# A second, token-major load of x and ScalarE row sums in place of squares added up by GpSimd, in a hybrid encoder layer on 8 cores

**Profiler page.** How to read it: one execution, slowest core, us unless ns; L and a number is a source line. 1 busy time by engine, 2 the same in 40 slices (tenths; PEclk the granted TensorE clock), 3 DMA queues, 4 the chain that set the end, 5 groups by cost and what they waited for, 6 DMA issues and landing times. The chain is left out here.

```text
span 538.5 us, 7420 instructions; the slowest of 8 cores (535.4 to 538.5 us)
## 1 busy us (share of the span) xinstructions
PE 484.0 (90%) x2914; PEld 407.0 (76%) x2914; DVE 358.6 (67%) x394; ACT 258.5 (48%) x508; POOL 200.2 (37%) x110
## 2 busy tenths in 40 slices
PE   0979989999999999777787999999997999999986
PEld 0666768888899955433443789999997998999986
DVE  2385739855344449999996667667698778464664
ACT  3775333322113578666554222262665665464644
POOL 0455400000000155658665601024665668333331
PEclk9989989999999999899877999999999999999999
DMA  8937102202031200000000650307776777877721
GB/s 197 253 118 207 40 2 77 86 5 78 1 138 58 84 1 1 0 1 2 0 0 0 190 214 2 119 0 207 270 237 202 232 236 221 269 241 259 253 75 49
DMA packets 17786, 62.23 MB, mean 116 GB/s; under 512 B 2423, under 2 KB 3383, under 8 KB 17496
## 3 DMA queue, kind: packets, MB, share of 16 engines
q1 hardware_dynamic: 17752, 61.77, 36.6%
HBM read 61.10 MB, written 0.66 MB: 115 GB/s over the span
## 5 line engine op out<-in xcount | busy, mean ns | idle before, releaser
L1426 DVE TENSOR_TENSOR wsl<-ring,wsh 128x1024 fp32r<-128x1024 f32 x46 | 71.0, 1549 | 46.0 <-ACT wsh L1179 46.0
L1179 ACT ACTIVATE wsh<-ring 128x1024 fp32r<-128x1024 f32 x69 | 72.7, 1057 | 44.2 <-PE ps L871 44.1
L1336 POOL TENSOR_TENSOR wsl<-ring,wsh 128x1024 fp32r<-128x1024 f32 x23 | 56.5, 2458 | 69.7 <-ACT wsh L1179 69.7
L870 PE MATMUL ps<-xwp,wsh 128*128 128x320 f32 x256 | 68.0, 349 | 5.3 <-POOL wsl L1336 3.9
L870 PE MATMUL ps<-hidp,wsh 128*128 128x320 f32 x256 | 66.6, 346 | 0.6 <-issue 0.6
L1336 POOL TENSOR_TENSOR Y<-Y,prod 128x512 f32<-128x512 f32 (+1 forms) x30 | 52.2, 1752 | 30.3 <-DVE prod L1426 28.9
L524 PE MATMUL ps<-XH,wh 128*128 128x512 f32 (+1 forms) x192 | 51.9, 380 | 12.7 <-ACT wh L1027 12.7
L871 PE MATMUL ps<-xwp,wsl 128*128 128x160 f32 x256 | 60.4, 236 | 0.0
L871 PE MATMUL ps<-hidp,wsl 128*128 128x160 f32 x256 | 60.3, 236 | 0.0
L870 PEld LDWEIGHTS ps<-xwp,wsh 128*128 128x128 f32 x256 | 48.0, 188 | 7.2 <-issue 5.5
L524 PE MATMUL ps<-XL,wh 128*128 128x512 f32 (+1 forms) x192 | 49.6, 368 | 4.0 <-DVE XL L1429 4.0
(11 more groups left out here) (244 smaller groups left out, 1057.3 us busy)
## 6 DMA issues: line engine op xcount, KB each, us to landing
ring<-ring SPq DMA_DIRECT2D x81, 512.0 KB, 4.6
xraw<-xT SPq DMA_DIRECT2D x8, 640.0 KB, 7.7
ring<-wz SPq DMA_DIRECT2D x8, 512.0 KB, 6.5
early<-ring SPq DMA_DIRECT2D x3, 512.0 KB, 5.7
wql<-wql SPq DMA_DIRECT2D x1, 1024.0 KB, 4.9
plew<-plew SPq DMA_DIRECT2D x1, 1024.0 KB, 12.8
fmask<-mask SPq DMA_DIRECT2D x2, 384.0 KB, 12.4
wqb<-wqb SPq DMA_DIRECT2D x1, 768.0 KB, 4.0
```

Of the source, the lines that this page charges most:

```text
L870: mm(out, cols(wsh[i % 3], k, P), moving, start=k0 + k == 0, stop=k0 + k == last)
L1179: fn(wsh[i % 3][:, :], raw_tile(r)[:, :], ACT.Copy).then_inc(ws_hi, 1)
L1336: return G.tensor_tensor(out, a, b, op)
L1426: return V_.tensor_tensor(out, a, b, op)
```

**Timings so far.**

- times of three runs: 542.59, 542.4, 540.84 us (median 542.4)
- span of the profiled execution, slowest core: 538.5 us
- spans of the eight cores: 535.4 to 538.5 us
- TensorE matmul busy: 484.0 us (90%)
- VectorE / ScalarE / GpSimd busy: 358.6 / 258.5 / 200.2 us
- loaded from HBM: 61.10 MB
- first matmul: 12.7 us
- matmuls of the token sums: 2.29 us from 58.99 us
- DMA rate, 12.7 to 35 us / 35 to 44 us: 200 / 189 GB/s

**Reference program.**

```python
def _rmsnorm(x, w):
    x32 = x.astype(F32)
    y = x32 * lax.rsqrt(jnp.mean(x32 * x32, axis=-1, keepdims=True) + EPS)
    return (y * w.astype(F32)).astype(x.dtype)
...
    xn = _rmsnorm(x, attn_norm_w)
    proj = xn @ w_in
    o1 = HY_STREAMS * HY_WIDTH
    o2 = o1 + Q_LORA
    o3 = o2 + KV_LORA
    hy, q_lat, kv_lat, k_rope = proj[..., :o1], proj[..., o1:o2], proj[..., o2:o3], proj[..., o3:]
    y_hy = _hyena(hy, conv_w, conv_b, filt_w1, filt_b1, filt_freq, filt_w2, filt_b2, filt_w3, filt_bias)
    y_mla = _mla(q_lat, kv_lat, k_rope, q_a_norm_w, w_q_b, kv_a_norm_w, w_kv_b, q_norm_w, k_norm_w)
    mix = jnp.concatenate([_rmsnorm(y_hy, hy_out_norm_w), _rmsnorm(y_mla, mla_out_norm_w)], axis=-1)
    x = x + mix @ w_out
    h = _rmsnorm(x, mlp_norm_w) @ w_mlp1
    x = x + jnp.square(jax.nn.relu(h)) @ w_mlp2
```

**Patch.** x is passed a second time, token-major (xtok: ten tiles of 128 tokens x 1024 channels, 512 KB each, 5 more MB to load). ScalarE squares each tile in place and sums it along the free axis, so the mean comes straight from `xsum`; the GpSimd adds and the token sums on TensorE are gone. The x rows get six buffers, and the token tiles five. The two spreads stand later in TensorE's order (after the last step of tile 2, and after the first step of tile 3). The first loads are in another order, with the masks, xo, w3 and the rest behind all token tiles. The fourth weight tile is split before RX is copied, not after; the raw copy of tile 1 no longer waits for hst, since fmask has moved.

```diff
+XRAW, XTOK = 6, 5
...
         qhs, qhr = [at(n, 2 * NH, 7744 + 64 * k) for k, n in enumerate(["qhs", "qhr"])]
         rxot = at("rxot", 2, 7872)
         nmax = at("nmax", 2 + NH, 7904)
+        xsum = at("xsum", TT, 7968)
...
-        sq = [at("sq0", T, C0 + 5120), at("sq1", T, C0 + 5120 + 5152)]
-        xss = at("xss", T, C0 + 5120 + 2 * 5152)
+        xtok = [at(f"xtok{s}", D, a) for s, a in enumerate(
+            (C0, C0 + 20576, C0 + 5120, C0 + 5120 + 5152, C0 + 5120 + 2 * 5152))]
...
-        xraw = [at(f"xraw{s}", T, X0 + 5120 * s) for s in range(3)]
+        xraw = [at(f"xraw{s}", T, a) for s, a in enumerate(
+            [X0 + 5120 * s for s in range(3)] + [C0 + 5120 + 5152 * s for s in range(3)])]
         wkvr = at("wkvr", KD * KVR, X0)
         wkvc = at("wkvc", KD * 2 * KVR, X0 + 5120, F32R)
         kvt = at("kvt", TT * KVR, X0 + 15360)
         sqo = at("sqo", KD * XO, X0)
         raw = [at(f"raw{s}", T, X0 + 5248 + 5120 * s) for s in range(2)]
-        fmask = at("fmask", LAGS, X0 + 15360)
+        fmask = at("fmask", LAGS, X0 + 15488)
...
         prm_in, con_in, filt_in, w3_in, xo_in, rows_in = [sem(n) for n in ("prm_in", "con_in", "filt_in", "w3_in", "xo_in", "rows_in")]
-        x_in = [sem(f"x_in{s}") for s in range(3)]
+        x_in = [sem(f"x_in{s}") for s in range(XRAW)]
         wz_in = [sem(f"wz_in{s}") for s in range(2)]
         wkvr_in, wkvb_in, wql_in, wqb_in, ropek_in = [
             sem(n) for n in ("wkvr_in", "wkvb_in", "wql_in", "wqb_in", "ropek_in")]
-        ring_in = [sem(f"ring_in{s}") for s in range(RING)]
+        slot_in = [sem(f"slot_in{s}") for s in range(RING)]
         y_out = sem("y_out")
         const_ready = sem("const_ready")
         turn_ready, filt_mm, filt_lin, filt_arg, filt_sin, hst_ready, filt_step = [
             sem(n) for n in ("turn_ready", "filt_mm", "filt_lin", "filt_arg", "filt_sin", "hst_ready", "filt_step")]
-        x_hi, x_lo, x_sq, x_ss, tok_sum, ms_ready, rms_ready, rxo_ready, root_done, xdiag_ready, rx_mm, rx_cp = [
-            sem(n) for n in ("x_hi", "x_lo", "x_sq", "x_ss", "tok_sum", "ms_ready", "rms_ready", "rxo_ready", "root_done", "xdiag_ready",
+        x_hi, x_lo, x_sq, ms_ready, rms_ready, rxo_ready, root_done, xdiag_ready, rx_mm, rx_cp = [
+            sem(n) for n in ("x_hi", "x_lo", "x_sq", "ms_ready", "rms_ready", "rxo_ready", "root_done", "xdiag_ready",
...
-            return ring_in[q % RING], 16 * (q // RING + 1)
+            return slot_in[q % RING], 16 * (q // RING + 1 + (TT // XTOK if q % RING < XTOK else 0))
...
             def load(dst, src, done):
                 sp.dma_start(dst, src).then_inc(done, 16)
+            def rows(k):
+
+                if k >= XRAW:
+                    sp.wait_ge(x_lo, k - XRAW + 1)
+                    sp.wait_ge(x_hi, k - XRAW + 1)
+                load(xraw[k % XRAW][:, :], cols(A["xT"], k, T), x_in[k % XRAW])
+
+            def tokens(t):
+
+                if t >= 2:
+                    sp.wait_ge(x_lo, KD if t >= XTOK else t + 2)
+                if t >= XTOK:
+                    sp.wait_ge(x_sq, t - XTOK + 1)
+                load(xtok[t % XTOK][:, :], A["xtok"][t], slot_in[t % XTOK])
+
             load(prm[:, :], A["prm"], prm_in)
-            load(cols(xraw[0], 0, T), cols(A["xT"], 0, T), x_in[0])
+            rows(0)
             load(wraw[0][:, :], A["wz"][0], wz_in[0])
+            load(wraw[1][:, :], A["wz"][1], wz_in[1])
+            rows(1)
             load(feat[:, :], A["feat"], filt_in)
             load(fw1[:, :], A["fw1"], filt_in)
             load(fw2[:, :], A["fw2"], filt_in)
-            load(wraw[1][:, :], A["wz"][1], wz_in[1])
-            load(cols(xraw[1], 0, T), cols(A["xT"], 1, T), x_in[1])
-            load(ident[:, :], A["con"][:, 0:P], con_in)
-            load(ones[:, :], A["con"][:, P:2 * P], con_in)
-            load(cols(xraw[2], 0, T), cols(A["xT"], 2, T), x_in[2])
+            rows(2)
+            rows(3)
+            rows(4)
+            rows(5)
+            rows(6)
+            tokens(0)
+            rows(7)
+            tokens(1)
+            tokens(2)
+
+            sp.wait_ge(w_lo, 1)
+            load(wraw[0][:, :], A["wz"][2], wz_in[0])
+            for t in range(3, TT):
+                tokens(t)
+                if t == 5:
+                    load(ident[:, :], A["con"][:, 0:P], con_in)
+                    load(ones[:, :], A["con"][:, P:2 * P], con_in)
             for side in range(2):
                 load(fmask[64 * side:64 * side + 64, :], A["mask"][side:side + 1, :].broadcast_to([64, LAGS]), w3_in)
-            for k in range(3, KD):
-
-                sp.wait_ge(x_lo, k - 2)
-                sp.wait_ge(x_sq, k - 2)
-                load(xraw[k % 3][:, :], cols(A["xT"], k, T), x_in[k % 3])
...
-            for i in range(2, 2 * CT):
+            for i in range(3, 2 * CT):
...
             for r in range(R_OUT):
-                load(ring[r][:, :], A["ring"][r], ring_in[r])
+                load(ring[r][:, :], A["ring"][r], slot_in[r])
...
-            def token_sums():
-                pe.wait_ge(x_ss, KD - 1)
-                pe.wait_ge(filt_lin, 6)
-                for t in range(TT):
-                    ins = mm(bank(6)[:, t:t + 1], cols(xss, t, P), ones[:, 0:1], start=True, stop=True)
-                ins.then_inc(tok_sum, 1)
-
             def spread_rx(part):
                 if part == 0:
                     pe.wait_ge(xdiag_ready, TT)
+                    pe.wait_ge(filt_lin, 6)
...
-            shared(2, {1: token_sums, 4: lambda: spread_rx(0), 6: lambda: spread_rx(1)})
-            shared(3, {7: lambda: turn_z(0, 0)})
+            shared(2, {7: lambda: spread_rx(0)})
+            shared(3, {0: lambda: spread_rx(1), 7: lambda: turn_z(0, 0)})
...
             def x_high(k):
-                act.wait_ge(x_in[k % 3], 16 * (k // 3 + 1))
-                fn(cols(XH, k, T), xraw[k % 3][:, :], ACT.Identity, scale=par("attn_norm", k)).then_inc(x_hi, 1)
-
-            def x_square(k):
-                if k >= 2:
-                    act.wait_ge(x_ss, max(1, k - 2))
-                fn(sq[k % 2][:, :], xraw[k % 3][:, :], ACT.Square).then_inc(x_sq, 1)
+                act.wait_ge(x_in[k % XRAW], 16 * (k // XRAW + 1))
+                fn(cols(XH, k, T), xraw[k % XRAW][:, :], ACT.Identity, scale=par("attn_norm", k)).then_inc(x_hi, 1)
+
+            def x_square(t):
+
+                x = xtok[t % XTOK][:, :]
+                act.wait_ge(slot_in[t % XTOK], 16 * (t // XTOK + 1))
+                fn(x, x, ACT.Square, accum_out=xsum[:, t:t + 1]).then_inc(x_sq, 1)
...
-                if i:
-                    act.wait_ge(hst_ready, 1)
-                else:
-                    act.wait_ge(x_sq, KD)
+                if i == 0:
+                    act.wait_ge(x_lo, KD)
...
-            x_square(0)
             split(1)
             x_high(1)
-            x_square(1)
             x_high(2)
             filter_turns(0, 0)
             filter_turns(0, 1)
-            x_square(2)
             x_high(3)
             filter_turns(0, 2)
-            x_square(3)
             x_high(4)
             filter_sine(0)
-            for k in range(5, KD):
-                x_square(k - 1)
-                x_high(k)
-                if k == 6:
-                    filter_turns(1, 0)
-                    filter_turns(1, 1)
+            x_high(5)
+            x_high(6)
+            filter_turns(1, 0)
+            filter_turns(1, 1)
+            x_square(0)
+            x_high(7)
             filter_turns(1, 2)
-            x_square(KD - 1)
+            x_square(1)
+            x_square(2)
             split(2)
             raw_copy(0)
             filter_sine(1)
             raw_copy(1)
+            for t in range(3, TT):
+                x_square(t)
             act.wait_ge(xo_in, 16)
             act.wait_ge(x_lo, KD)
             fn(sqo[:, :], xo[:, :], ACT.Square).then_inc(sqo_done, 1)
+            split(3)
             rx_copy(0)
             rx_copy(1)
             for i in range(2 * CT):
-                if i + 3 < 2 * CT:
+                if 0 < i < 2 * CT - 3:
...
-            pool.wait_ge(x_sq, 2)
-            add(xss[:, :], sq[0][:, :], sq[1][:, :]).then_inc(x_ss, 1)
-            for k in range(2, KD):
-                pool.wait_ge(x_sq, k + 1)
-                pool.wait_ge(x_ss, k - 1)
-                add(xss[:, :], sq[k % 2][:, :], xss[:, :]).then_inc(x_ss, 1)
...
             def x_low(k):
                 dve.wait_ge(x_hi, k + 1)
-                axpy(cols(XL, k, T), xraw[k % 3][:, :], par("attn_norm", k), cols(XH, k, T).bitcast(F32), ALU.subtract
+                axpy(cols(XL, k, T), xraw[k % XRAW][:, :], par("attn_norm", k), cols(XH, k, T).bitcast(F32), ALU.subtract
...
-            dve.wait_ge(tok_sum, 1)
-            mean_eps(xms[:, :], bank(6, TT), D).then_inc(ms_ready, 1)
+            dve.wait_ge(x_sq, TT)
+            mean_eps(xms[:, :], xsum[:, :], D).then_inc(ms_ready, 1)
...
             for t in range(TT):
```

(5 more changed lines are left out.)

**After the run.** Slower: a run takes 2.2% more time than it did.

The changed kernel takes 555.0 us (median of four runs, 553.68 to 555.75) against 542.2 us before (540.84 to 542.59). The ratio is 1.022, with a 95% interval of 1.0187 to 1.0254. It is slower, by 12.9 us of the medians (whose own ratio is 1.024, inside the interval).

A forecast was written before the change was run, and what follows sets the result against it. The prediction took TensorE as the bound, its third evacuation waiting for RX: RX 5 us late, less 1.2 us returned by hoisting low(3), about 3.5 us lost, so 545.8 us against 542.2 before, range 538.5 to 549.5.

The forecast's parts named there:

- diagonal blocks complete: On VectorE, after the product hst times fmask and the token means: xdiag complete near 76.5 instead of 69.0 us.
- third evacuation: Moving out TensorE's third tile, which needs RX; began at 91.09 us before, and work after the fourth tile needs it.
- Gains for TensorE that don't reach the end: TensorE gets some 10 us ahead, but stands and waits for RX, so the gains are lost there.
- the XL waits: TensorE's 4.0 us of waits for XL, to be ended by six x buffers and no GpSimd adds.
- the old xdiag wait: TensorE's 2.4 us wait for xdiag in the kernel before, forecast to go.
- Its lead: TensorE about 6 us earlier by the end of the first two tiles, some 10 us ahead when it waits for RX.
- The mechanism: On VectorE, hst times fmask comes before the token means and waits for masks and w3, now behind the last token load.
- The start of the product: VectorE's hst times fmask starts near 68 instead of 60.7 us; masks out near 57.5, then some 11 us of queue.
- RX only 5 us late, with the product 7.3 us late: RX, the spread reciprocal norm of each token, complete near 82 us instead of 77.02, the product starting near 68.
- Hoisting low(3) returns 1.2 us: Taking low(3) out of VectorE's way returns 1.2 us of RX's 5 us delay.
- The sum and the range: 5 us for late RX less 1.2, about 3.5 us lost; 545.8 us, range 538.5 to 549.5; slower at chance 0.62.
- The way to the other side: Masks and w3 land in 6 us or go out 5 us earlier: RX near 73, 538 us; chance of faster 0.25.

**Why the prediction was right in its direction and wrong in its size.**

The forecast was 3.5 us lost, with 538.5 to 549.5 us as the range; measured are 555.0 us, 12.9 us lost. The main cause is ScalarE's order. Two kinds of step stand late in it: the rounding of the eighth x row (XH), behind an 8.65 us wait for the filter's matmuls, and seven of the ten token squares, behind the second raw copy. The last token loads need what these steps free: the queue stands until 46.6 us for the eighth row, and until 59.9 us for the squares. Since one queue issues in program order, the masks, xo, w3 and the fourth weight tile stand behind those loads. VectorE stands 16.05 us for w3, with the token means behind that, and RX, which VectorE needs to move out every finished tile, comes 11 us late (86.2 instead of 75.2 us, median of the cores). With ScalarE's order alone changed, so that the eighth row's XH and five squares run before the second filter layer and the other five squares before the second raw copy, the masks go out at 37.8 instead of 59.9 us, and the kernel takes 535.8 us instead of 555.0, 1.2% less than before the change. Which part of that each of the two moves gives was not tried.

How late each step came against the kernel before, in us, and how late it was forecast:

| step | forecast | slowest cores | median of the cores |
|---|---|---|---|
| start of hst times fmask | 7.3 | 10.1 | 10.9 |
| diagonal blocks complete | 7.5 | 10.0 | 10.8 |
| RX complete | 5 | 9.0 | 11.0 |
| third evacuation | 3.8 | 9.0 | 11.0 |
| means of the key-value latent (kvms) | | 13.1 | 12.6 |

- **Gains for TensorE that don't reach the end: right in kind.** The prediction said that the XL waits, the token sums and the old xdiag wait would go, and that the lead would be lost at RX. The 4.0 us for XL are gone, and TensorE stands 12.8 us for the diagonal blocks. Its lead was overstated, though: on the slowest cores tile 2 starts at 51.98 instead of 55.05 us, 3 us earlier and not 6, and on the median core at 50.2 instead of 54.9.
- **The mechanism: right.** The prediction named VectorE's product hst times fmask, which waits for w3, with the token means behind it. It stood 16.05 us there. The kernel before, with these loads made late and nothing else, took 553.5 us against 543.4.
- **The start of the product: mis-sized.** It was forecast 7.3 us late and came 10.9 us late. The masks went out at 58.1 us on the median core (59.9 on the slowest), close to the 57.5 forecast. Most of the error is the landing: the product started 12.6 us after the masks were issued (median; 10.9 to 13.8 on the eight cores), where 10.5 was forecast. Why the cores differ in this no run shows. Also, the 60.7 us of before was that of a late core; the median is 59.9.
- **RX only 5 us late, with the product 7.3 us late: wrong.** The prediction took 5.5 us from the last diagonal block to RX, against 8.0 on the core that it had read, and named no row for the 2.5 us that this returns. It took 7.0 us on the slowest core, and on the median core 7.3 instead of 6.4. TensorE had stood 12.8 us by then, and its granted clock was 0.50, the lower level of 1.2 GHz, from 79 to 84 us; the four matmuls of the first spread took 3.78 instead of 2.67 us.
- **"Hoisting low(3) returns 1.2 us": wrong.** This is VectorE's subtraction for the fourth weight tile, made before RX instead of behind the first evacuation. From RX complete to the third evacuation it took 14.07 us before and 14.05 after. The subtraction had run while VectorE would otherwise have waited for ScalarE's x1c: with it gone, VectorE idles 1.53 us at that place. A step taken out from under another engine's step returned nothing here.
- **What follows the third evacuation: left out.** The sum ended there. Behind it TensorE waits 2.3 us for zc and 0.8 us, and its granted clock is at the lower level from 103 to 107 us, after it had idled. From the third evacuation to kvms the median core took about 90.8 us instead of 89.7, and cores 6 and 7 took 93.6 and 93.8, so this adds 1 us on most cores and 4 on these two. It isn't the long stall that does it: the kernel before with only the loads late stood 13.7 us at the spread, had no wait for zc, and took 89.7 us here, while the kernel of 535.8 us has the wait of 2.3 us for zc and took 90.9. It comes with another part of the change. The later place of the spreads, which leaves TensorE less work between RX and the transposes of zc, would do this, but was not tried alone, and why cores 6 and 7 lose 4 us stays open.
- **The sum and the range.** The sum was written as 5 - 1.2 and put at 3.5; it is 3.8. It let a delay of 7.3 us shrink to that by two returns, at RX and at the hoisting, of which the median core shows neither. With the right delay (11 us) and no return, the same reasoning gives 11 us and more. The range (538.5 to 549.5 us) held only cases in which the product was at most a few microseconds later than computed.
- **The way to the other side: half right.** The prediction said that with the masks out 5 us earlier RX would be complete near 73 us and the time 538 us. By its own terms RX would have come at 77 (82 less 5). The masks, xo and w3 issued before the last five token loads, at about 32 us, didn't give 538 but 549.2 us, with RX at 78.5 (median): VectorE then stood 8.8 us for the tenth square, a second wait under the first that the prediction didn't name. Only the change of ScalarE's order, which made both the squares and the masks early, gave 535.8 us, with RX at 68.2. That this order was the lever it didn't see; it took the places of the steps there as given.

The granted clock (third number from the end) in the changed kernel, slowest core, behind the 12.8 us wait and behind the two small ones:

```profile
79.00:82.00 3.00, 2.92 (x5) 1.38 (x5) 1.11 (x2) 1.06 (x1) 0.00 (x0) 0.50 0.30 122
...
84.00:90.00 6.00, 6.00 (x31) 5.09 (x31) 2.38 (x3) 2.70 (x3) 0.00 (x0) 1.00 0.12 46
...
103.00:107.00 4.00, 4.00 (x15) 3.42 (x15) 3.27 (x3) 1.22 (x3) 0.00 (x0) 0.50 0.00 0
108.00:112.00 4.00, 4.00 (x24) 3.43 (x23) 0.39 (x2) 1.26 (x3) 0.00 (x0) 1.00 0.00 0
```

Two partial cures show how waits hide one another. Besides the early masks just told, moving VectorE's product behind the diagonal blocks gave 552.6 us: ScalarE then stood 6.6 us for the fourth weight tile, from the same late queue, ahead of RX's copy. Moving the masks and the squares together gave 542.1 us, worse than the squares alone, since the masks then took the queue ahead of token tiles that ScalarE waited 10.1 us for.

What the extra 5 MB cost by themselves wasn't measured alone. They do not keep the kernel from being faster than before, as the run with 535.8 us has them too. Nor was the later place of the spread tried alone: with xdiag complete at 79.0 us and TensorE there at 66.3, it wasn't what RX waited for in the changed kernel.

**What to carry to other kernels.**

Where one queue issues all loads in program order, a buffer that is freed late holds every load behind it: for each new load with a wait, ask which instruction frees its buffer, where that stands in its engine's order, and what is queued behind. Here it paid to place the consumers that free buffers into ScalarE's idle stretches (535.8 us), and more than to move the loads (549.2 us). When a load is moved forward, look for the next wait under the one that goes. And when a sum of a delay and its returns comes out small, give the range the size of the terms, not of the difference.

**What the runs showed of the hardware that wasn't expected.**

**VectorE got faster when GpSimd's adds went.** Groups by line of VectorE, of the kernel before and of the changed one (busy us, mean ns):

```profile
L1429 DVE SCALAR_TENSOR_TENSOR XL<-xraw,prm,XH 128x1280 fp32r<-128x1280 f32 x8 | 18.4, 2312 | 20.4 <-ACT XH L1016 20.4
```

```profile
L1443 DVE SCALAR_TENSOR_TENSOR XL<-xraw,prm,XH 128x1280 fp32r<-128x1280 f32 x8 | 12.3, 1548 | 24.6 <-ACT XH L1037 24.6
```

The same operation of the same shape took 2312 ns in the mean with GpSimd's adds in the kernel and 1548 ns without them, 6 us over the eight. Of the eight before, the four that hardly met an add took 1.53 to 1.55 us each, the one that met the end of one 1.93, and the three that ran beside adds 3.1 to 3.6 us. The ten diagonal blocks took 4.2 us beside GpSimd's fold of sqo (its halving by adds), and 2.05 us with VectorE's product moved behind them, where the fold began only after they were done (73.38 against 72.74 us). The Trainium skill, SBUF — State Buffer, section "SBUF: two separate sides", says that VectorE operations with two SBUF inputs, or in a two-port mode, and GpSimd operations take one shared pair of ports as an exclusive lock for the whole instruction. By that rule the adds, which read SBUF, hold up XL; the trace agrees.

**One die ran at 0.81 for a while, with TensorE never idle.** The changed kernel, core 7 (of the second die) and core 3 (of the first), stretches of 6 us (length, then busy us of PE, PEld, DVE, ACT and POOL; granted clock, DMA share, GB/s):

```profile
34.00:40.00 6.00, 6.00 (x26) 4.77 (x25) 0.00 (x0) 0.00 (x0) 0.00 (x0) 0.81 0.19 75
40.00:46.00 6.00, 6.00 (x22) 3.98 (x22) 1.33 (x1) 3.85 (x5) 0.00 (x0) 0.81 0.00 0
```

```profile
34.00:40.00 6.00, 6.00 (x26) 3.96 (x24) 0.00 (x0) 0.71 (x1) 0.00 (x0) 1.00 0.20 79
40.00:46.00 6.00, 6.00 (x27) 4.28 (x27) 1.55 (x1) 4.23 (x7) 0.00 (x0) 1.00 0.00 0
```

All four cores of the second die show 0.81 in both stretches, those of the first 0.92 to 1.00. TensorE was busy throughout before it and in it. In it the triples of matmuls followed one another every 0.66 instead of 0.59 us. This is between the two levels of 1.2 and 2.4 GHz. The Trainium skill, TensorE: Matmul & The Clock Gate, section "Seeing it yourself", names a peak-current limit that takes a whole die to 13/16 of the clock (81.2%) once three of its cores run dense matmuls, for as long as the load lasts. The trace agrees with that number and with the whole die moving together. It doesn't agree that such a load is enough: the four cores of the first die had TensorE just as busy (6.00 of 6.00 us) at 0.92 to 1.00, and core 7 was back at 1.00 from 48 us on, with TensorE busy until 50.8. An estimate from the pace of the triples: over these 12 us it costs that die some 1.3 us (12 x 0.07 / 0.66). Tile 2 started at 50.9 us on the second die and at 49.7 on the first (medians), so this is a part of why TensorE's lead was smaller than forecast.
